# Second mixer: two attentions in groups of four heads, placed between projection slots; masked maximum in one pass

**Trace summary.** How to read it: one execution, slowest core, us unless ns; L and a number is a source line. 1 busy time by engine, 2 the same in 40 slices (tenths; PEclk the granted TensorE clock), 3 DMA queues, 4 the chain that set the end, 5 groups by cost and what they waited for, 6 DMA issues and landing times.

```text
span 1948.0 us, 28028 instructions
## 1 busy us (share of the span) xinstructions
PE 1873.1 (96%) x11149; PEld 1624.0 (83%) x11149; DVE 1472.1 (76%) x1547; ACT 1140.9 (59%) x1236; POOL 68.8 (4%) x101
## 2 busy tenths in 40 slices
PE   7979999999999799999999999999999999899998
PEld 6858889999867688888888888888888887799997
DVE  5787656556643588888988888888898887687685
ACT  6441244334343676767777677677676766566653
POOL 0020000000011000000000000000000000201010
PEclk9999999999977899999999999999999999899999
DMA  7200045554410688989989889898898988434441
GB/s 325 87 1 1 1 151 179 189 180 168 161 55 1 259 346 349 361 333 370 362 340 362 351 345 361 333 380 346 346 354 341 369 355 331 175 133 149 157 146 44
DMA packets 64208, 467.44 MB, mean 240 GB/s; under 512 B 7248, under 2 KB 7376, under 8 KB 7888
## 3 DMA queue, kind: packets, MB, share of 16 engines
q1 hardware_dynamic: 64080, 465.66, 61.5%
HBM read 464.58 MB, written 1.05 MB: 239 GB/s over the span
## 4 chain that ended last, share of the span: by engine, by line
PE 84%; DVE 8%; ACT 3%; issue 2%; DMA 1%; POOL 1%; ACTq 0%; DVEq 0%; SPq 0%; POOLq 0%
PE bank L552 82%; PE bank L562 2%; DVE split_ring L1901 1%; ACT arena L1369 1%; ACT split_ring L1369 1%; DMA weight_ring<-w_dram 1%; DVE operand_low L1942 1%; DVE moe_pair_low L2476 0%; DVE arena L1932 0%; DVE arena L2630 0%; DVE arena L1911 0%; ACT moe_pair_high L1369 0%; ACT late_high L1369 0%; ACT L1369 0%; ACT operand_high L1369 0%
## 5 line engine op out<-in xcount | busy, mean ns | idle before, releaser
L2476 DVE TENSOR_TENSOR moe_pair_low<-weight_ring,moe_pair_high 128x2048 fp32r<-128x2048 f32 x225 | 506.6, 2287 | 11.6 <-ACT moe_pair_high L1369 11.3
L1369 ACT ACTIVATE moe_pair_high<-weight_ring 128x2048 fp32r<-128x2048 f32 x225 | 427.3, 1919 | 33.2 <-DMA weight_ring<-w_dram 32.0
L552 PE MATMUL bank<-moe_pair_high,operand_high 128*128 128x512 f32 x896 | 353.7, 395 | 4.9 <-DVE operand_low L2483 3.3
L552 PE MATMUL bank<-moe_pair_high,operand_low 128*128 128x512 f32 x896 | 352.5, 393 | 0.0
L552 PE MATMUL bank<-moe_pair_low,operand_high 128*128 128x512 f32 x896 | 349.9, 391 | 0.0
L552 PE MATMUL bank<-operand_high,split_ring 128*128 128x256 f32 x1536 | 333.7, 290 | 11.3 <-DVE split_ring L1901 11.2
L1369 ACT ACTIVATE arena<-bank 128x256 f32<-128x256 f32 (+4 forms) x209 | 90.6, 441 | 369.7 <-PE bank L552 332.2
L552 PEld LDWEIGHTS bank<-operand_high,split_ring 128*128 128x128 f32 x1536 | 261.0, 196 | 15.6 <-DVE split_ring L1901 13.1
L552 PEld LDWEIGHTS bank<-moe_pair_high,operand_high 128*128 128x128 f32 x896 | 168.7, 188 | 40.7 <-issue 3.5
L552 PEld LDWEIGHTS bank<-moe_pair_high,operand_low 128*128 128x128 f32 x896 | 168.4, 188 | 38.2
L552 PEld LDWEIGHTS bank<-moe_pair_low,operand_high 128*128 128x128 f32 x896 | 168.8, 188 | 36.7
(11 more groups left out here) (316 smaller groups left out, 3204.4 us busy)
## 6 DMA issues: line engine op xcount, KB each, us to landing
weight_ring<-w_dram SPq DMA_DIRECT2D x381, 1024.0 KB, 6.9
arena<-w_dram SPq DMA_DIRECT2D x55, 1024.0 KB, 4.8
constants<-const_dram SPq DMA_DIRECT2D x1, 3124.0 KB, 18.4
parameters<-param_dram SPq DMA_DIRECT2D x1, 2896.5 KB, 25.7
hT<-x_dram SPq DMA_DIRECT2D x1, 1024.0 KB, 5.1
out_dram<-squares SPq DMA_DIRECT2D x4, 256.0 KB, 2.1
constants<-const_dram SPq DMA_DIRECT2D x1, 128.0 KB, 4.7
parameters<-param_dram SPq DMA_DIRECT2D x1, 54.5 KB, 4.8
```

The source lines that it names most:

```text
L552: return pe.matmul(out, lhsT, rhs, start=start, stop=stop, skip_group_check=True)
L1369: return act.activation(out, in_, f, **kw)
L2476: tt(low_, raw_, high_.bitcast(F32), ALU.subtract).then_inc(moe_split, 1)
```

**Starting point.**

| | value |
|---|---|
| median of 3 runs | 1946.1 us |
| profiled execution, its own time | 1949.75 us |
| span of the profile | 1948.0 us |
| PE busy | 1873.1 us (96%) |
| DVE busy | 1472.1 us (76%) |
| ACT busy | 1140.9 us (59%) |
| POOL busy | 68.8 us (4%) |
| PE on the chain that ended last | 84% of the span |

**Reference program.**

```python
def odd_layer(h, norm_mix, w_in, fox_bf, w_out, ...):     # h: 256 tokens x 1024
    u = rmsnorm(h, norm_mix)
    proj = u @ w_in                                        # two sets of q, k, v: 8 heads of 64 each
    fox_cols, moba_cols = proj[..., :FOX_COLS], proj[..., FOX_COLS:]
    y_c = forgetting_attention(*split_cols(fox_cols, FOX_SIZES), fox_bf)     # logits + decay, causal
    y_d = moba_attention(*split_cols(moba_cols, MOBA_SIZES), cos_r, sin_r)   # rotary q and k, causal
    h = h + jnp.concatenate([y_c, y_d], axis=-1) @ w_out
    ...

def block_causal_attention(q, k, v, scale, log_decay_cum=None):
    ...
    logits = jnp.where(k_pos[None, :] <= q_pos[:, None], logits, -jnp.inf)
    p = jax.nn.softmax(logits, axis=-1).astype(v.dtype)
    return jnp.einsum('bhqk,bhkd->bhqd', p, v)
```

**Change tried.** The 12 slots come in another order: half of the forgetting attention's q and k, then its values, and so on in groups of four heads. Each pair of heads' scores, turns and weighted sums stands between two slots. The last four heads stand between parts of the output projection, whose first four or six input chunks are multiplied before the last heads' results exist; two of its PSUM banks are taken from the scalar channel, and each bank is first zeroed with one matmul. The rotary step works on half of q or k at a time. Mask, scaling and maximum are one `tensor_tensor_reduce` for each of the two parts of a head (it keeps the negated logits and their minimum, and the exponential takes them with scale -1), in place of one masked copy of both parts and two `tensor_reduce`; this holds in the late mixers too. The rotary scratch gets memory of its own.

```diff
-        IN1_ORDER = (6, 7, 8, 9, 0, 1, 2, 3, 4, 5, 10, 11)
+        IN1_ORDER = (0, 2, 4, 1, 3, 5, 6, 8, 10, 7, 9, 11)
-        r1a, r1b = att_area[:, 0:2 * T], att_area[:, 2 * T:4 * T]
+        r1a, r1b = a1.take(2 * T), a1.take(2 * T)
...
# TensorE
-            attention(fox_scores, fv, NH, values)
-            pe.wait_ge(S["rope_done"], 1 + NH // 2 + GC)
-            attention(head_scores(mq, mk), mv, 2 * NH)
-            operand["first"] = {0: operand["pieces"] + 1, 4: operand["pieces"] + 2, 6: operand["pieces"] + 3}
-            operand["pieces"] += 3
-            for _ in range(N_OUT):
-                project(V, 0, x=y_parts)
...
+            scores(0)
+            scores(1)
+            project(V)
+            heads_in[4] = V.np
+
+            scores(2)
+            scores(3)
+            turned(0)
+            turned(1)
+            project_tok(A)
+
+            weighted(0)
+            turned(2)
+            turned(3)
+            project(V)
+            queries = V.np
+
+            weighted(2)
+            pe.wait_ge(V.freed, heads_in[4])
+            scores(4)
+            scores(5)
+            partners(mq, 0, queries)
+            project(V)
+            keys = V.np
...
+            pe.wait_ge(A.freed, A.np - 2)
+            out_begin(0, early_out)
+            out_part(0, range(0, 4))
+            weighted(10)
+            pe.wait_ge(S["rope_done"], 1 + NH // 2 + GC)
+            scores(12)
+            scores(13)
+            out_begin(1, early_out, 1)
+            out_part(1, range(0, 4))
+            scores(14)
+            scores(15)
+            pe.wait_ge(A.freed, A.np)
+            turned(12, late_A)
+            turned(13, late_A)
+            out_part(0, (4, 5))
+            out_part(1, (4, 5))
+            weighted(12)
+            turned(14, late_A)
+            turned(15, late_A)
+            out_begin(2, V, 1)
+            out_part(2, range(0, 4))
+            weighted(14)
+            out_part(2, (4, 5, 6))
+            out_part(0, (6,))
+            out_part(1, (6,))
+            out_end(0, early_out, out_part(0, (7,)))
+            out_end(1, early_out, out_part(1, (7,)))
+            out_end(2, V, out_part(2, (7,)))
+            out_begin(3, V)
+            out_end(3, V, out_part(3, range(DC)))
...
# VectorE
+            def lowest(out, raw, mask, scale, least):
+
+
+                return dve.tensor_tensor_reduce(out, raw, mask, -scale, 3e38, ALU.add, ALU.min, least)
+
-                        V.free(stt(Lg[i % NL], bank[:, 0:384], scale, m384, ALU.mult, ALU.add))
-                        dve.wait_ge(V.freed, V.nc)
-                        st.lone(dve.tensor_reduce(nmx[:, i, 0:1], Lg[i % NL][:, 0:P], AX_X, ALU.max, negate=True))
-                        st.say(dve.tensor_reduce(nmx[:, i, 1:2], Lg[i % NL][:, P:384], AX_X, ALU.max, negate=True), "nmax_ready")
+                        st.say(lowest(Lg[i % NL][:, 0:P], bank[:, 0:P], m384[:, 0:P], scale, nmx[:, i, 0:1]), "nmax_ready")
+                        st.say(lowest(Lg[i % NL][:, P:384], bank[:, P:384], m384[:, P:384], scale, nmx[:, i, 1:2]), "nmax_ready")
+                        st.wait_said("nmax_ready")
+                        V.free(dve.memset(tiny[:, 136:137], 0.0))
...
+            logits(0)
+            logits(1)
+            lo(w1 + 6)
+            norms(0)
+            norms(1)
+            scaled(fk[:, 2:4, :], inv2)
+            logits(2)
+            logits(3)
+            lo(w1 + 7)
...
# ScalarE
-                    act.wait_ge(S["nmax_ready"], n0 + h + 1)
+                    act.wait_ge(S["nmax_ready"], 2 * (n0 + h) + 1)
...
+            hi(w1 + 7)
+            exps(0)
+            exps(1)
+            hi(w1 + 8)
+            exps(2)
+            exps(3)
+            taken_turned(0)
+            taken_turned(1)
+            tokens(fv, 1)
...
```

More of the change, by code:

```diff
@@ L102, in shape_constants @@
     dil = np.where(count > 0, np.log(np.maximum(count, 1)), NEG)
-    for name, m in (("causal", causal), ("dilated", dil)):
+    for name, m in (("causal", causal), ("dilated", dil * HD ** 0.5)):
         c[name] = np.concatenate([m[:P, :P], m[P:, :]], 1)
@@ L306, in program @@
         V = Channel((2, 3, 4, 5), sem("psum_for_vector"), sem("vector_read_psum"))
+        late_A = Channel((), sem("turned_for_scalar"), sem("scalar_read_turned"))
+        early_out = Channel((), sem("out_for_vector"), sem("vector_read_out"))
         class Step:
@@ L476, in program, with logits_of @@
         cos_late, sin_late = yc_[:, 0:T], yc_[:, T:2 * T]
+        def logits_of(n):
+            if n >= 3 * NH:
+                return late_Lg[n % NH]
+            return Lg[(n if n < NH else n - NH) % NL]
         nmx = tiny[:, 80:96].rearrange("p (n k) -> p n k", k=2)
@@ L1039, in _ @@
             A.fill(sums_of_sums(bank, sq_, 6))
[L1040 to L1051, removed]
             bank = V.claim(pe)
@@ L1057, in _ @@
             project(V)
-            pe.wait_ge(V.freed, keys)
-            rope(mk, GC, "full")
-            project(V)
[L1061 to L1065, removed]
+            heads_in = {0: V.np}
+            pe.wait_ge(S["inv_ready"], 2)
+            bank = A.claim(pe)
+            for a in range(TT):
+                last = tr(bank[:, a * P:(a + 1) * P], inv2[:, a * P:(a + 1) * P])
+            A.fill(last)
+            project_tok(A)
+            project(V)
             pick = C("pick8")
+            turned_at = {}
             def fox_scores(h, bank):
@@ L1076, in fox_scores, with scores @@
                 return last
-            def values(i):
-                if i < 3:
-                    project_tok(A)
-            attention(fox_scores, fv, NH, values)
-            pe.wait_ge(S["rope_done"], 1 + NH // 2 + GC)
-            attention(head_scores(mq, mk), mv, 2 * NH)
-            operand["first"] = {0: operand["pieces"] + 1, 4: operand["pieces"] + 2, 6: operand["pieces"] + 3}
-            operand["pieces"] += 3
-            for _ in range(N_OUT):
-                project(V, 0, x=y_parts)
+            def scores(n):
+                bank = V.claim(pe)
+                V.fill(fox_scores(n, bank) if n < NH else head_scores(mq, mk)(n - NH, bank))
@@ new lines, in turned, with weighted @@
+            def turned(n, ch=A):
+                pe.wait_ge(S["prob_ready"], NH + n + 1)
+                bank = ch.claim(pe)
+                for lo in (0, P, 2 * P):
+                    last = tr(bank[:, lo:lo + P], logits_of(NH + n)[:, lo:lo + P])
+                turned_at[n] = (ch.freed, ch.fill(last))
+            def weighted(n):
+                v = fv if n < NH else mv
+                bank = V.claim(pe)
+                pe.wait_ge(*turned_at[n + 1])
+                for g in (n, n + 1):
+                    h = g % NH
+                    o = bank[HD * (g % 2):HD * (g % 2) + HD, :]
+                    mm(o[:, 0:T], v[:, 0, h * HD:(h + 1) * HD], PTs[g % 4][:, 0:T], stop=False)
+                    last = mm(o[:, P:T], v[:, 1, h * HD:(h + 1) * HD], PTs[g % 4][:, T:T + P], start=False)
+                V.fill(last)
@@ new lines, in partners @@
+            def partners(x, c, slot):
+                pe.wait_ge(V.freed, slot)
+                bank = V.claim(pe)
+                V.fill(mm(bank[:, :], C("partner_full"), x[:, c:c + 2, :]))
+            pe.wait_ge(V.freed, heads_in[0])
+            pe.wait_ge(S["fox_d"], 1)
+            scores(0)
[6 more added lines that the diff above has]
+            turned(1)
+            project_tok(A)
@@ new lines, in _ @@
+            weighted(0)
[10 more added lines that the diff above has]
+            keys = V.np
+            scores(6)
+            scores(7)
+            turned(4)
+            turned(5)
+            project_tok(A)
+            partners(mk, 0, keys)
+            weighted(4)
@@ new lines, in _ @@
+            turned(6)
+            turned(7)
+            project(V)
+            queries = V.np
+            weighted(6)
+            pe.wait_ge(S["rope_done"], 1 + NH // 2 + 2)
+            scores(8)
+            scores(9)
+            partners(mq, 2, queries)
+            project(V)
+            keys = V.np
+            scores(10)
+            scores(11)
+            turned(8)
+            turned(9)
+            project_tok(A)
+            partners(mk, 2, keys)
+            weighted(8)
+            turned(10)
@@ new lines, in _, with out_begin @@
+            turned(11)
+            early_out.which = (A.which[A.np % 4], A.which[(A.np + 1) % 4])
+            late_A.which = (A.which[(A.np + 2) % 4], A.which[(A.np + 3) % 4])
+            first_out = wn[0]
+            y_piece = operand["pieces"]
+            operand["pieces"] += 4
+            out_banks = {}
+            def out_begin(i, ch, ahead=0):
+                pe.wait_ge(split[0], first_out + i + 1)
+                bank = ch.claim(pe, ahead)[:, :]
+                mm(bank, zero16[:, :], zero16[:, 0:1].broadcast_to([P, 512]), stop=False)
+                out_banks[i] = bank.rearrange("p (j t) -> p j t", j=2)
@@ new lines, in out_part @@
```

(196 more changed lines are left out.)

15 lines of the change are left out of this document (removed).

**Outcome.** The kernel now needs 1.0% less time.

The changed kernel takes 1929.6 us (median of 5 runs, 1916.8 to 1933.3) against 1946.1 us before (5 runs, 1944.8 to 1950.1). The ratio is 0.9895, 95% interval 0.9872 to 0.9918: about 1.0% faster. The runs of the changed kernel spread over 16 us, those of before over 5 us. The profiled execution is the fastest of the five (1916.8 us, span 1914.9, mean granted clock 0.983; the median run has a span of 1927.8 us at 0.977).

What follows compares the result with a forecast made beforehand. TensorE was taken to set the time where the change acts: 16 to 19 us from clock plus 4.2 us of idle give 20 to 23 us, less 3 us, net 18 us: 1928 us, range 1919 to 1938 us.

Steps and rivals of the forecast that it cites:

- the heads alone run at the lower clock: Second mixer's lone-head stage: 43 us with TensorE busy 38.76 us at a clock of 0.51; the change removes it.
- its 38.76 us become 19 to 22 us: TensorE's lone-head matmuls, moved between slots at full clock, take 22.4 or 19.4 us: 16 to 19 us won.
- 4.2 us of idle hidden: TensorE's 4.2 us of waits for the single-head chain vanish, as about 8 us of slot work cover each group.
- The other side: Mixed tail at half clock from the last input slot: output projection costs 25 us more, near 1958 us; slower given 0.05.
- New waits in the tail: Tail half slots of about 4 us must cover the heads' chain; 3 us put against the gain.
- The merged maximum is off the path: VectorE's merged maximum saves some 0.4 us per head, off the path in late mixers too; counted as nothing.

**Why the prediction was right in its total, and where two of its steps missed.**

The main cause of the measured outcome is TensorE's clock in the second mixer. With the heads alone TensorE was busy 41.8 of 46 us at a granted clock of 0.52 (the lower level, 0.50, nearly all the time); with the heads between slots this stretch is gone. Over the whole mixer 26.5 us of clock were lost before and 8.3 and 16.8 us in two traces of the changed kernel, and TensorE's idle fell from 8.6 us to 4.5 and 5.4 us. The mixer went from 180.5 us to 159.8 and 168.6 us. The second cause is the merged maximum, worth 6 to 7 us, mainly in the first mixer. That the clock follows what stands between the heads, and not only the waits, was shown in one trace of the kernel before with ten extra 128-row matmuls ahead of each lonely head: the stretch stood at 1.00 with the same 41.8 of 46 us busy and 119 more matmuls in it. Five of its ten runs took 1941.8 to 1951.0 us, as if the 130 matmuls were free; the other five took 1958.6 to 1965.7 us.

Point by point:

- *TensorE sets the time, and the heads alone run at the lower clock; that stage disappears.* Right for the second mixer. In the first mixer, where the change acts too, the chain of waits runs through VectorE's eight heads.
- *At full clock its 38.76 us become 19 to 22 us, with 4.2 us of idle hidden: 20 to 23 us, less 3 us of new waits, 18 net.* Too much for the usual run. The mixer got 20.7 us shorter in one trace of the changed kernel (the one that took 1916.8 us), but 11.9 us in a second trace of it, and 9.1 us in the trace of the changed order with the old maximum, which as a whole measured 0.59% (11.6 us). The step that failed is the silent one that all the interleaved work would run at full clock since the projections before did. It does not: in the second trace the clock fell to 0.5 at each of the four pairs of forgetting heads' scores, matmuls on 64 and 8 rows, and 55 us of input slots had a mean clock of 0.84 with TensorE busy all the time. With those 8-row matmuls widened to 128 rows, of which 120 are zeros, at the same 0.43 us each, the stretch stood at 1.00, the mixer took 159.3 us and the kernel 1918.7 us, 11 us less than the change.
- *The other side: the tail runs at half clock too, and the time ends near 1958 us.* It did not: the four heads and the output projection ran at 1.00 (570 to 608 us in the first trace), and the falls came between the input slots. By its own terms, 25 us lost and 10 us won, that rival gives 1961 us.
- *New waits in the tail, 3 us.* 1.5 us, both for the turns of heads 12 and 13 in the trace of the changed kernel. The two zeroing matmuls that it shows take 0.39 us each. With the last four heads taken out of the output projection the kernel took 1935.0 us, 5 us more; its trace shows TensorE idle 7.1 us of 16.9 there.
- *The merged maximum is off the path, so I count nothing.* Wrong. Alone it made the kernel before 0.37% faster (0.23 to 0.51%, 7.2 us), and taking it out of the change cost 6.2 us. It acts in the first mixer, which the prediction did not look at: of the 34.1 us from the first head's mask to the first matrix inverse behind the eight heads, VectorE was busy 29.6 us before and TensorE 23.9 us, and the chain of waits runs through the masked copies and reductions. With the merged maximum VectorE is busy 26.2 us and the stretch takes 31.0 us. In two other traces with the old maximum it took 36.6 us, at a clock of 0.91 and 0.85 in place of 0.95 to 0.97, so part of the gain there goes with TensorE's clock.

The misses cancel, and that is luck: some 6 us too much was counted for the order and 6 to 7 us too little for the maximum, and the total of 1928 us met 1929.6 us.

What stays open: why one trace of the changed kernel had one fall and the other four; why the lone heads ran half of their stretch at full clock in one run of the kernel with the maximum alone, and why the runs with extra matmuls between them fall into two sets; whether the 64-row matmuls add to the falls; and by what path the heads in the output projection save some 4 us behind the mixer. From the count of expert passes to the end, every trace with these heads there takes 1292.5 to 1294.9 us and every other 1297.0 to 1298.5 us, the changed kernel with its last four heads apart (1298.2 us) among them, so the saving goes with this part of the change. In the windows it lies where the experts end and the late mixers begin, with a clock of 0.80 to 0.84 in place of 0.74. The prediction had no term for it.

**What to carry to other kernels.**

Here 8-row fp32 matmuls among 64-row ones cost TensorE its clock where the profile shows it never idle (0.84 over 55.00 busy us of 55.00), and the same matmuls on 128 rows, the added ones zeros, did not (1.00 over 55 us), at 431 ns each where the first trace of the change has 428 on 8 rows. In a kernel with such work, read the clock where it stands, and try both changes measured here: 128-row matmuls between its parts (a clock of 0.52 became 1.00 in the traced run), and zero rows up to 128 where the time stays the same. When a helper used in several stages changes, look at each stage that calls it: the stage named in the change may hide its gain and another may show it. A profiled run can be 13 us faster than the median of its kernel, so read the mean clock of every run before a difference of traces is taken for the change's worth.

**What the runs showed of the hardware.**

- TensorE's granted clock fell from 1.00 to 0.52 (second trace of the change, 493.4 to 500.5 us) while the profile shows it busy without a gap (55.00 of 55.00 us), at pairs of heads' scores on 64 and 8 rows, and was back at 0.99 from 500.5 us, 5 us after 128-row matmuls had begun (495.44 us). With 128 rows in place of 8 it did not fall (55 us at 1.00, and 1911.4 to 1920.4 us for the kernel).
- The added rows were all zeros. Multiplying by zeros was enough (1.00 over those 55 us), at 431 ns in place of 428 ns for 256 columns.
- The clock can go two ways in one kernel: with filler matmuls between the heads five runs took 1941.8 to 1951.0 us (mean clock 0.981 to 0.986 over the whole run) and five 1958.6 to 1965.7 us (0.971 to 0.978).
- The masked minimum in one instruction takes 0.28 us for 128 columns and 0.42 us for 256 out of PSUM, about what a 128- or 256-column reduction alone took (0.29 and 0.41 us), followed by a read of the accumulator of 0.08 us.
